# Expert products of 512 columns issued as two products of 256 columns

### What does this kernel compute?

```python
def hier_moe(x, w_rg, b_rg, w_re, b_re, w_gate, w_up, w_down):
    ...
    y = jnp.zeros_like(xf)
    for e in range(N_EXPERTS):
        hid = jax.nn.silu(xf @ w_gate[e]) * (xf @ w_up[e])
        y = y + combine[:, e:e + 1] * (hid @ w_down[e])
    return y.reshape(shp)
```

### What was edited?

In the helper that issues the three products, each is now issued for columns 0 to 255 and for columns 256 to 511. All three products of the first half come before those of the second. Only the first half's first product opens the accumulation of a bank.

```diff
                 def parts_product(bank, x, x_lo, w, w_lo, start, stop):
 
-                    mm(ps[:, bank, :], x, w, start=start, stop=False)
-                    mm(ps[:, bank, :], x, w_lo, start=False, stop=False)
-                    return mm(ps[:, bank, :], x_lo, w, start=False, stop=stop)
+                    for half in range(2):
+                        cols = slice(half * F // 2, (half + 1) * F // 2)
+                        dst = ps[:, bank, cols]
+                        mm(dst, x, w[:, cols], start=start and not half, stop=False, skip_group_check=True)
+                        mm(dst, x, w_lo[:, cols], start=False, stop=False, skip_group_check=True)
+                        ins = mm(dst, x_lo, w[:, cols], start=False, stop=stop, skip_group_check=True)
+                    return ins
```

### What does the profiler show before the change?

One profiled execution on the slowest core, in us unless ns is written; L12 is line 12 of the kernel. 1 busy time (PEld: TensorE's weight loads), 2 busy tenths in 40 slices (PEclk: granted clock), 3 DMA queues, 4 the chain that ended last, 5 costly groups with the idle time before them and its releaser, 6 DMA issues.

```text
span 1367.0 us, 16373 instructions
## 1 busy us (share of the span) xinstructions
PE 1289.7 (94%) x6333; PEld 1012.2 (74%) x6334; DVE 986.0 (72%) x1004; ACT 688.3 (50%) x633; POOL 251.5 (18%) x259
## 2 busy tenths in 40 slices
PE   7999999988999999998999999998899999999897
PEld 5885446877788787877778884687678887887676
DVE  3799663147988888885746999514798888997564
ACT  4001551144688777772740002514477877876364
POOL 2230454001123322210001001020112332220000
PEclk9999999999999999999999999999899999999997
DMA  9878273066899999985460303023489999997301
GB/s 340 307 274 337 93 264 108 1 229 228 285 372 369 315 368 374 371 328 196 152 246 1 123 2 123 1 69 125 167 290 394 387 308 384 390 372 291 143 1 62
DMA packets 121716, 314.09 MB, mean 230 GB/s; under 512 B 9036, under 2 KB 9696, under 8 KB 119584
## 3 DMA queue, kind: packets, MB, share of 16 engines
q1 hardware_dynamic: 105806, 251.94, 50.9%
q0 software_dynamic: 13616, 56.54, 11.3%
q10 hardware_dynamic: 2234, 4.75, 1.0%
HBM read 304.20 MB, written 26.70 MB: 242 GB/s over the span
## 4 chain that ended last, share of the span: by engine, by line
PE 69%; DVE 15%; DMA 7%; ACT 4%; issue 3%; SPq 1%; POOL 0%; DVEq 0%; ACTq 0%
PE ps L1940 19%; PE ps L2242 10%; PE ps L2244 9%; PE ps L2243 9%; DMA ring<-in_w_gate_e 7%; PE ps L1895 4%; DVE arena L1825 3%; PE ps L2395 2%; PE ps L2040 2%; PE ps L2396 2%; PE ps L2397 2%; DVE ring L1364 2%; PE ps L1903 1%; DVE ring_parts L1646 1%; DVE arena L1371 1%
## 5 line engine op out<-in xcount | busy, mean ns | idle before, releaser
L2243 PE MATMUL ps<-ring_parts,arena_parts 128*128 128x512 f32 x768 | 301.3, 392 | 0.0
L1940 PE MATMUL ps<-xnT,ring 128*128 128x260 f32 x1280 | 284.1, 383 | 3.6 <-DVE arena L1356 1.6
L1940 PEld LDWEIGHTS ps<-xnT,ring 128*128 128x128 f32 x1280 | 242.6, 190 | 43.0 <-issue 2.7
L1646 DVE TENSOR_TENSOR ring_parts<-ring,arena_parts 128x2048 fp32r<-128x2048 f32 x96 | 218.8, 2289 | 34.6 <-ACT arena_parts L1101 33.4
L1646 DVE TENSOR_TENSOR ring_parts<-ring,xnT_parts 128x2048 fp32r<-128x2048 f32 x96 | 218.3, 2289 | 33.3 <-ACT xnT_parts L1101 32.3
L1101 ACT ACTIVATE xnT_parts<-ring 128x2048 fp32r<-128x2048 f32 x96 | 182.2, 1916 | 75.2 <-PE ps L2244 50.7
L1101 ACT ACTIVATE arena_parts<-ring 128x2048 fp32r<-128x2048 f32 x96 | 182.0, 1914 | 75.7 <-PE ps L2244 39.2
L2243 PEld LDWEIGHTS ps<-ring_parts,arena_parts 128*128 128x128 f32 x768 | 145.4, 189 | 29.2
L2242 PE MATMUL ps<-arena_parts 128*128 128x512 f32 x384 | 155.3, 404 | 11.6 <-issue 4.3
L2242 PE MATMUL ps<-xnT_parts,arena_parts 128*128 128x512 f32 x384 | 152.9, 398 | 6.6 <-DVE arena_parts L1650 4.1
L2244 PE MATMUL ps<-arena_parts 128*128 128x512 f32 x384 | 152.1, 396 | 0.0
(11 more groups left out here) (333 smaller groups left out, 1663.6 us busy)
## 6 DMA issues: line engine op xcount, KB each, us to landing
ring<-in_w_gate_e SPq DMA_DIRECT2D x32, 2048.0 KB, 19.2
ring<-in_w_up_e SPq DMA_DIRECT2D x32, 2048.0 KB, 20.1
ring<-in_w_down_e SPq DMA_DIRECT2D x32, 2048.0 KB, 19.7
ring<-in_w_ple_gate SPq DMA_DIRECT2D x4, 2048.0 KB, 8.1
ring<-y_rows SPq DMA_DIRECT2D x16, 512.0 KB, 7.2
ring<-in_w_in_c SPq DMA_DIRECT2D x4, 2048.0 KB, 9.4
ring<-in_w_in_ab SPq DMA_DIRECT2D x3, 2048.0 KB, 45.5
x_rows<-arena ACTq DMA_DIRECT2D x10, 416.0 KB
```

Of the source, the lines that this page charges most:

```text
L1646: v.tensor_tensor(w_lo, w, high[hu0 % 4].bitcast(F32), ALU.subtract).then_inc(s_lo, 1)
L1940: ins = mm(s[:, half, 0:HALF], w[:, k, :], x[:, half * HALF:(half + 1) * HALF], start=(k == 0), stop=(k == n - 1))
L2243: mm(ps[:, bank, :], x, w_lo, start=False, stop=False)
```

### How fast was the old version?

| what | value |
|---|---|
| time, median of 3 runs | 1370.0 us (1368.73 to 1370.64) |
| span of the profiled execution | 1367.0 us |
| PE (matmul) busy, instructions | 1289.7 us, 6333 |
| PEld (weight load) busy, instructions | 1012.2 us, 6334 |
| DVE, ACT busy | 986.0 us, 688.3 us |
| high by low products (L2243): mean of one, of its load | 392 ns, 189 ns |
| HBM read and written over the span | 242 GB/s |

### What was expected?

TensorE's expert products were taken to set the pace, transfers close behind. Of 16 us saved on TensorE, 12 us lay on the chain and about 7 us remained after transfers, giving 1363 us, range 1350 to 1402.

### What happened to the run time?

Change in run time: +2.2%.

The changed kernel takes 1398.0 us (median of 4, 1391.7 to 1407.4) against 1370.3 us: the ratio is 1.0215, with a 95% interval of 1.0181 to 1.0249, so about 28 us are lost. The profiled executions are among these runs, one of the slower of the changed kernel (1402.3 us, a span of 1400.5) and the fastest of the kernel before (1368.7 us, a span of 1367.0); so their traces lie 33.5 us apart where the medians lie 28 apart.

The account below looks back on a forecast made before the run.

Parts of the forecast that it names:

- What bounds the stage: Expert stages: TensorE's products, 28% of the chain of waits, set the pace; transfers run close behind at DMA share 0.98.
- 256 columns take 110 ns: Expert products on TensorE: each half follows the last after about 110 ns, a pair 220 ns for 227.
- a fixed excess of the long form: Expert products: the small excess of 512-column products falls away at 256 columns, 7 ns a pair.
- 16 us less: TensorE's time over all split expert products: 7 ns x 2,304 = 16 us saved.
- the way to the other side: Expert products: load disturbs or doesn't hide; 120 ns each, 30 us added, 1400 us; slower by over 0.2%: chance 0.32.
- What the transfers take back: Expert weight transfers: they take back a third to a half of the 12 us gain, leaving about 7 us.

### Why was the prediction wrong?

The measured time was 1398.0 us for 1370.3, slower by 2.15% (1.81 to 2.49), where 1363 us and a gain were predicted. The predicted range, 1350 to 1402, took in the measured time only because it was stretched to a loss that was held for the less likely way. Two causes share the loss about evenly. With TensorE's loop over the experts written out, and so without its turn, the split kernel took 1384.7 us, still 1.13% (0.78 to 1.47) slower than the kernel before, some 15 us: that is the price of the products. The other 1.0%, some 13 us, went with the turn of the loop.

- **What bounds the stage.** The prediction took TensorE's products as what sets the pace, with the weight transfers close behind. That held: the products' share of the chain of waits rose from 28% to 34%, and longer products became a longer kernel.
- **The step that failed: 256 columns take 110 ns.** It was read from plain f32 products of 128 columns, whose columns cost twice as much, on the ground that a fixed excess of the long form would fall away with the shorter one. That ground was a misreading: 470 ns for 512 plain columns was the mean of two products, the first of which, behind products of another size, was followed after 0.51 us; the second is followed after 0.43, less than four times the 110 ns of 128 columns (TensorE's timeline, start us and duration us):

```profile
170.94 0.59 PE L2091 MATMUL ps<-arena,tri 128*128 128x512 f32 x1
171.37 0.49 PE L2094 MATMUL ps<-rstd,ones 128*128 128x384 f32 x1
```

So the plain rows showed no excess that a shorter form loses, and nothing of what the experts' format pays. In the format of the experts a product of 256 columns took 120 ns, and the pair 240 instead of 228 ns. Cut into 384 and 128 columns, they took 176 and 110 ns; the columns alone, taken from products at half clock, are 160 and 53. So every product above a floor of 110 ns pays 13 to 16 ns beyond its columns, and 512 columns paid it once. The excess was a cost of each product, not of length. In sum TensorE was busy 20.6 us longer without the stalls, where 16 us less had been counted.

- **Why the excess is there.** The prediction named as the way to the other side a load that disturbs the stream or doesn't hide, at 120 ns, a pair 240 and 1400 us in all. The 120 and 240 ns were right, but the load's length explains them at most in part: with loads of 64 or of 16 columns instead of 128 for two of three products, three products took 350 ns instead of 360, so at least 8 of the 13 ns stay with hardly any load. Whether they hang on having a load at all is open. That 1400 us came so near to 1398.0 was luck: the longer products alone were worth some 15 of the 28 us, and the rest came from the instructions. Adding alternately into two halves of the bank left 119 ns, so it is no wait for the PSUM columns either.
- **The step that was missing: the instructions.** Nothing in the prediction counted the doubled instructions. The loop body of six experts, 1,008 recorded instructions of TensorE before and 1,872 after, was no longer there for its second turn and was brought again: 22 packets of instructions a layer instead of 7 or 8, one stall of 4.9 us a layer at the turn that no engine ended and into which a packet falls, and products at half clock behind it. With the loop written out the stalls were gone and 13 us with them. With only gate and up split, the layer whose instructions came in 20 packets stood 2.9 us at the turn and 3.2 us shortly after it, the one with 11 didn't.
- **What the transfers take back.** A third to a half of any gain was to be lost to them. In a loss the same slack works the other way: without the stalls 20.6 us of longer products cost 15.7 us, as TensorE's idle time shrank by 4.9 us; the transfers of gate weights, 7% of the chain of waits before, were no longer on it.

The rule in the Trainium skill that bears on the first miss stands in "TensorE: Matmul & The Clock Gate" (section "Wait — 56ns, not 53.3ns?"): back to back, a matmul costs its columns plus some 2.5 ns at the full clock, and nothing on top at half clock. The trace agrees at half clock, with 427 ns for 512 columns, and in size for plain f32, where a column takes 0.83 ns at the full clock (512 take 0.85 us at half clock): 110 ns for 107 at 128 columns, 0.43 us for 427 ns at 512. In the experts' format, with a load for each product, it is 13 to 16 ns.

### What carries over to other kernels?

Cutting a matmul multiplies whatever is paid per product, and this is read from dense rows of the same format at full clock, less the columns' time from rows at half clock; a row in another format, or a mean over a start that is shifted by a change of size, can mislead by as much as the whole effect. Where a change multiplies instructions inside a hardware loop, look at the instruction queue's packets and at the first instruction after the loop turns: an idle time there that no engine ended and into which a packet falls points to a fetch, and here it also cost clock behind it.

### What did the runs show of the hardware?

- Products of 128 columns in the experts' format, each with a full load, came every 110 ns though their columns need 53. At 512 columns a product with its load came every 228 ns for 213 of columns, so a load recorded with some 190 ns is hidden but for 14 ns at most.
- The extra 13 to 16 ns of a product appear at full clock only. At half clock 512 columns took 427 ns and 256 took 213, so there the split costs nothing.
- Shortening two of three loads from 128 to 64 columns took 10 ns from three products; from 64 to 16 it changed nothing more (350 ns in either case).
- A stop of 4.9 us at the turn of a loop was followed by a stretch with a granted clock of 0.65 over 4 us, the lower level (1.2 GHz) for most of it.
- A loop of TensorE over 1,008 recorded instructions turned back without bringing any again; over 1,872 it brought them again in every case here, and over 1,584 in one layer and not in the other.
